# A decoder layer on eight cores: later token-row load, one more stage room, a single accumulator, compression in two blocks

**Profile.** The page is one execution under the profiler, slowest core; times in us unless marked ns, Lnnn a source line. Parts: engine busy times, 40 slices in busy tenths (PEclk is TensorE's granted clock), DMA queues, the critical chain, the costliest instruction groups (busy, mean ns, idle before and its releaser), DMA issues.

```text
span 924.8 us, 11882 instructions; the slowest of 8 cores (916.0 to 924.8 us)
## 1 busy us (share of the span) xinstructions
PE 893.6 (97%) x4169; PEld 696.7 (75%) x4169; DVE 744.3 (80%) x897; ACT 487.4 (53%) x657; POOL 32.0 (3%) x51
## 2 busy tenths in 40 slices
PE   7899999999999999999999999799999999999998
PEld 4556777766778788777777677688888888888886
DVE  2357888887888898788899779777877888989997
ACT  3222222225454613543533676767766777787784
POOL 1000000000005000000000110000000000000000
PEclk9999999999999999999999999878888889999999
DMA  8999998899999999988899699999999999999993
GB/s 265 335 318 334 323 328 280 271 303 313 311 280 282 327 333 330 306 255 268 245 336 326 215 339 318 339 322 341 321 340 320 341 319 339 318 342 325 335 331 125
DMA packets 79963, 284.30 MB, mean 307 GB/s; under 512 B 9205, under 2 KB 10485, under 8 KB 79135
## 3 DMA queue, kind: packets, MB, share of 16 engines
q1 hardware_dynamic: 79904, 283.54, 94.7%
HBM read 282.95 MB, written 0.55 MB: 307 GB/s over the span
## 4 chain that ended last, share of the span: by engine, by line
PE 78%; DVE 7%; DMA 6%; issue 4%; ACT 3%; SPq 2%; DVEq 0%; ACTq 0%
PE PS L682 23%; PE PS L684 22%; PE PS L683 22%; DMA stage<-in_ada 4%; DMA xk<-in_x_keys 2%; DVE wlo L1508 1%; PE PS L743 1%; DMA stage<-in_weights 1%; PE PS L1003 1%; PE PS L976 1%; DVE acc L1528 1%; PE PS L993 1%; PE PS L790 1%; PE PS L983 1%; PE PS L926 1%
## 5 line engine op out<-in xcount | busy, mean ns | idle before, releaser
L1167 ACT ACTIVATE whi<-stage 128x1024 fp32r<-128x1024 f32 (+1 forms) x181 | 187.5, 1039 | 195.4 <-PE PS L684 159.2
L1508 DVE TENSOR_TENSOR wlo<-stage,whi 128x1024 fp32r<-128x1024 f32 (+1 forms) x181 | 216.0, 1206 | 29.4 <-ACT whi L1167 20.3
L1508 DVE TENSOR_TENSOR wlo_x<-stage,whi_x 128x1024 fp32r<-128x1024 f32 x63 | 77.1, 1224 | 17.7 <-ACT whi_x L1167 13.3
L1508 DVE TENSOR_TENSOR wlo_y<-stage,whi_y 128x1024 fp32r<-128x1024 f32 x63 | 77.1, 1224 | 15.8 <-ACT whi_y L1167 12.2
L682 PE MATMUL PS<-hhi,whi 128*128 128x512 f32 x192 | 80.4, 419 | 0.0
L1518 DVE CUSTOM_DVE_ANT_0 stage<-stage,silu_row 128x1024 f32<-128x1024 f32 x64 | 77.7, 1244 | 2.3 <-DVE nv L1612 1.0
L1167 ACT ACTIVATE whi_x<-stage 128x1024 fp32r<-128x1024 f32 x63 | 66.7, 1059 | 17.3 <-PE PS L684 17.3
L684 PE MATMUL PS<-hhi,wlo 128*128 128x512 f32 x192 | 75.2, 392 | 0.0
L683 PE MATMUL PS<-hlo,whi 128*128 128x512 f32 x192 | 75.1, 391 | 0.0
L682 PE MATMUL PS<-whi,h2hi 128*128 128x512 f32 x176 | 72.8, 414 | 1.7 <-DVE wlo L1508 1.7
L1167 ACT ACTIVATE whi_y<-stage 128x1024 fp32r<-128x1024 f32 x63 | 66.7, 1058 | 13.6 <-PE PS L684 13.1
(11 more groups left out here) (385 smaller groups left out, 1821.5 us busy)
## 6 DMA issues: line engine op xcount, KB each, us to landing
stage<-in_weights SPq DMA_DIRECT2D x316, 512.0 KB, 18.8
stage<-in_ada SPq DMA_DIRECT2D x176, 512.0 KB, 12.0
stage<-in_w_first SPq DMA_DIRECT2D x32, 384.0 KB, 15.9
xk<-in_x_keys SPq DMA_DIRECT2D x4, 1024.0 KB, 11.2
stage<-in_w_cmp SPq DMA_DIRECT2D x8, 512.0 KB, 6.3
silu_row<-silu_d SPq DMA_DIRECT2D x1, 1024.0 KB
rel<-line_d SPq DMA_DIRECT2D x8, 128.0 KB, 7.6
x<-in_x_own SPq DMA_DIRECT2D x1, 1024.0 KB, 5.0
```

The costliest lines, as they stand in the source:

```text
L1167: f(whi[c][:, 0:width(c)], src[:, 0:width(c)], ACT.Copy).then_inc(w_hi, 1)
L1508: v.tensor_tensor(wlo[c][:, 0:n], src[:, 0:n], whi[c][:, 0:n].bitcast(F32), ALU.subtract).then_inc(w_lo, 1)
```

**Starting point.**

| | before |
|---|---|
| median of the timed runs | 925.43 us (925.3 to 925.55, 2 runs) |
| profiled execution, its own time | 926.48 us |
| span of its slowest core (core 1) | 924.8 us |
| spans of the 8 cores | 916.0 to 924.8 us |
| PE / DVE / ACT busy on core 1 | 97% / 80% / 53% |
| DMA, mean over the span | 307 GB/s |

**Reference program.**

```python
mod = (silu(c) @ ada_w + ada_b)[:, None, :]
sh1, sc1, g1, sh2, sc2, g2 = jnp.split(mod, 6, axis=-1)
h = rms_norm(x, norm1_gain) * (1 + sc1) + sh1
proj = h @ w_in
...                       # fq, fk, fv, ff, nq, nk, nv, ng = split(proj)
kc = rms_norm(compress_blocks(nk[:, :, 0], cmp_pos[0], cmp_w1[0], cmp_w2[0]), k_gain[0])
vc = compress_blocks(nv[:, :, 0], cmp_pos[1], cmp_w1[1], cmp_w2[1])
...                       # forgetting attention; sparse attention with three branches
x = x + g1 * (y @ w_out)
h2 = rms_norm(x, norm2_gain) * (1 + sc2) + sh2
x = x + g2 * ((silu(h2 @ ffn_w_gate) * (h2 @ ffn_w_up)) @ ffn_w_down)

def compress_blocks(kv, pos_emb, w1, w2):      # 31 overlapping blocks of 32 tokens
    ...
    return silu(flat @ w1) @ w2                # flat: 32 * 128 wide
```

**Change tried.** Five things are done together.

1. The load of `x1` (1 MB), issued behind chunk `WO + 7`, is issued behind chunk `WO + 17`, with the same wait for chunk `WO` to be used ahead of it; the load of the row `g2` goes from `WO` to `WO + 2`.
2. There is an eighth stage room for the whole kernel. The space comes from laying small tiles over each other (`hidx` on `hid`, `w2` and `probc` on others, `join` elsewhere).
3. The sums of modulation blocks 4 to 6 (`g1`, `g2`) use one accumulator in place of two that alternate. Each step then waits for the step just before it, and the addition of the halves (`ada_summed`) goes.
4. The half of `acc` so freed is a stage room from start to end; before, it was one until `FV0 + 8` and again from `WO + 5`. `RNK + 4096` is one more room from `FF + 5`.
5. The compression layer's four parts in each of two rounds of `FK0` run in one piece behind the round's last projection, in place of one between each two of them.

```diff
-NSTAGE = 7
+NSTAGE = 8
...
-        acc = at("acc", [P, 2, CHUNK], F32, RACC)
+        acc = at("acc", [P, CHUNK], F32, RACC)
...
-        rooms += [(RACC + 4096, 0, e(FV0 + 8), late, None), (RACC, e(FK0), e(FV0 + 8), late + 1, "facc"),
+        rooms += [(RACC + 4096, 0, end, own_signal + 2, None), (RACC, e(FK0), e(FV0 + 8), late + 1, "facc"),
...
-        rooms += [(RACC, e(WO + 5), end, more + 7, "acc"), (RACC + 4096, e(WO + 5), end, more + 8, "acc")]
+        rooms += [(RACC, e(WO + 5), end, more + 7, "acc")]
...
-        rooms += [(RNK, e(FF + 5), end, more + 12, "second norm")]
+        rooms += [(RNK, e(FF + 5), end, more + 12, "second norm"), (RNK + 4096, e(FF + 5), end, more + 8, "second norm")]
...
-                if kind == "split" and n == WO:
+                if kind == "split" and n == WO + 2:
                     sp.wait_ge(o_pe, NH)
                     sp.dma_start(g2[0:1, :], A["bias_g2"]).then_inc(bias_in, 16)
-                if kind == "split" and n == WO + 7:
+                if kind == "split" and n == WO + 17:
                     sp.wait_ge(w_used, WO)
                     sp.dma_start(x1[:, :], A["x_own"]).then_inc(xo_in, 16)
...
                 own(names[0], 2 * (i % 4), c + 1, ohi, olo)
-                if i in (2, 3):
-                    hidden(4 * (i - 2))
                 columns("fk0", c, (1,))
                 own(names[0], 2 * (i % 4) + 1, c + 2, ohi, olo)
-                if i in (2, 3):
-                    hidden(4 * (i - 2) + 1)
                 columns("fk0", c, (2, 3))
                 own(names[1], 2 * (i % 4), c + 3, ohi, olo)
-                if i in (2, 3):
-                    hidden(4 * (i - 2) + 2)
                 own(names[1], 2 * (i % 4) + 1, c + 4, ohi, olo)
                 squares(c + 4)
                 if i in (2, 3):
-                    hidden(4 * (i - 2) + 3)
+                    for part in range(4):
+                        hidden(4 * (i - 2) + part)
...
-                if k < 2:
+                if k == 0:
                     if b > 4:
                         dve.wait_ge(mod_pe, PAIRS + 1 + 2 * (b - 4))
-                    v.tensor_scalar(part, w, silu_c[:, k:k + 1], None, ALU.mult).then_inc(ada_acc, 1)
+                    v.tensor_scalar(acc[:, :], w, silu_c[:, k:k + 1], None, ALU.mult).then_inc(ada_acc, 1)
                 else:
-                    dve.wait_ge(ada_acc, op - 1)
-                    v.scalar_tensor_tensor(out=part, in0=w, scalar=silu_c[:, k:k + 1], in1=part,
+                    dve.wait_ge(ada_acc, op)
+                    v.scalar_tensor_tensor(out=acc[:, :], in0=w, scalar=silu_c[:, k:k + 1], in1=acc[:, :],
                                            op0=ALU.mult, op1=ALU.add).then_inc(ada_acc, 1)
...
-            def ada_summed(b):
-
-                dve.wait_ge(ada_acc, KT * (b + 1))
-                v.tensor_tensor(acc[:, 0, :], acc[:, 0, :], acc[:, 1, :], ALU.add).then_inc(ada_sum, 1)
```

More of the change, by code:

```diff
@@ L135, in stream @@
     return out
-NSTAGE = 7
-NSIGNAL = NSTAGE + 10 + 13 + 2
+NSTAGE = 8
+NSIGNAL = NSTAGE + 10 + 13 + 3
 ROUNDS_MORE = 8
@@ L318, in hybrid_layer @@
         gate, gate_c = small("gate", [P, 24]), small("gate_c", [P, NH])
-        w2 = small("w2", [P, 2, P])
         hid_at, hid = m, small("hid", [P, 2, P])
-        hidx, join = small("hidx", [P, 2, 2 * NCMP]), small("join", [P, 64])
-        hidk, hidv = small("hidk", [P, 2 * NCMP]), small("hidv", [P, 2, 4, NCMP + 1])
+        hidx = at("hidx", [P, 2, 2 * NCMP], F32, hid_at)
+        hidk, (hidv_at, hidv) = small("hidk", [P, 2 * NCMP]), (m, small("hidv", [P, 2, 4, NCMP + 1]))
         kc, kcsq = small("kc", [P, 2 * NCMP]), small("kcsq", [P, 2 * NCMP])
@@ L326, in hybrid_layer @@
         cb = at("cmp_bias_of", [P, NH, NCMP], F32, m - 1024)
+        w2 = at("w2", [P, 2, P], F32, m - 1024)
         slots4 = small("slots4", [P, 4])
-        probc = small("probc", [P, NH, NCMP + 1])
+        probc = at("probc", [P, NH, NCMP + 1], F32, hidv_at)
         cmax, csum = small("cmax", [P, NH]), at("csum", [P, NH], F32, t16_at)
@@ L331, in hybrid_layer @@
         o_sq = [at(f"o_sq{i}", [P, P], F32, hid_at + 512 * i) for i in range(2)]
+        join = at("join", [P, 64], F32, m + 128)
         halves, ssn, ssf = at("halves", [P, 8, 2], F32, m), at("ssn", [P, P], F32, own_at), small("ssf", [P, P])
@@ L390, in hybrid_layer @@
         bias_added = sem("bias_added")
-        ada_sum = sem("ada_summed")
         ada_used, first_sb = sem("ada_used"), sem("first_sb")
@@ L404, in hybrid_layer @@
             "q_squared", "q_ln", "q_factor", "q_scaled", "q_turned", "q_done"))
-        unf, hid_exp, hid_done, hidT_pe, hidT_done, kcv_pe, kc_copied, kc_sq, kc_ss, kc_ln, kc_r, kc_ready, \
+        unf, hid_done, hidT_pe, hidT_done, kcv_pe, kc_copied, kc_sq, kc_ss, kc_ln, kc_r, kc_ready, \
             vc_ready = (sem(n) for n in (
-                "unfolded", "hid_exp", "hid_done", "hidT_pe", "hidT_done", "kcv_pe", "kc_copied", "kc_sq",
+                "unfolded", "hid_done", "hidT_pe", "hidT_done", "kcv_pe", "kc_copied", "kc_sq",
                 "kc_ss", "kc_ln", "kc_factor", "kc_ready", "vc_ready"))
@@ L798, in modulation_sum @@
             def modulation_sum(b):
-                pe.wait_ge(ada_sum, b - 3)
                 pe.wait_ge(bias_added, b - 3)
@@ L803, in modulation_sum @@
                     o, cols = begin(f"ada{b}{i}"), slice(CW * i, CW * (i + 1))
-                    mm(o, ones[:, :], acc[:, 0, cols], start=True, stop=True).then_inc(mod_pe, 1)
+                    mm(o, ones[:, :], acc[:, cols], start=True, stop=True).then_inc(mod_pe, 1)
             pe.wait_ge(consts, 1)
@@ L1369, in hidden_exp @@
                 o = bank_of("hidT")[:, 0:P].rearrange("p (b n) -> p b n", b=2)[:, :, 0:2 * NCMP]
-                f(hidx[:, :, :], o, ACT.Exp, scale=-1.0).then_inc(hid_exp, 1)
+                f(hidx[:, :, :], o, ACT.Exp, scale=-1.0).then_inc(hid_done, 1)
             def square_x1(i):
@@ L1411, in _ @@
                 for b in range(2):
-                    if c == FK0 + 16 + 5 * b:
+                    if c == FK0 + 17 + 5 * b:
                         hidden_parts_out(b)
@@ L1513, in ada @@
                 b, k = divmod(op, KT)
-                part, w = acc[:, k % 2, :], src[:, :]
+                w = src[:, :]
                 if b < 4:
@@ L1778, in hidden_out @@
             def hidden_out():
-                dve.wait_ge(hid_exp, 1)
+                dve.wait_ge(hid_done, 5)
                 dve.wait_ge(consts, 3)
@@ L1862, in gate_bias @@
             def gate_bias(b):
-                dve.wait_ge(ada_sum, b - 3)
+                dve.wait_ge(ada_acc, KT * (b + 1))
                 dve.wait_ge(bias_in, 16 if b < 6 else 32)
                 row = g1[0:1, CHUNK * (b - 4):CHUNK * (b - 3)] if b < 6 else g2[0:1, :]
-                v.tensor_tensor(acc[0:1, 0, :], acc[0:1, 0, :], row, ALU.add).then_inc(bias_added, 1)
+                v.tensor_tensor(acc[0:1, :], acc[0:1, :], row, ALU.add).then_inc(bias_added, 1)
             def later_modulation(b):
@@ L1919, in _ @@
                         forget_parts(n)
-                if c == FK0 + 16:
+                if c == FK0 + 17:
                     unfolded(1)
@@ L1959, in _ @@
                 elif b is not None:
-                    ada_summed(b)
                     gate_bias(b)
@@ L2064, in _ @@
             then(g.tensor_tensor(join[:, :], ident[:, 0:64], ident[:, 64:128], ALU.add))
-            then(g.memset(hid[:, :, :], 0.0))
             then(g.memset(slots4[:, :], 1.0))
@@ L2071, in _ @@
             g.memset(hidv[:, :, :, :], 0.0).then_inc(consts, 1)
-            g.memset(probc[:, :, :], 0.0).then_inc(consts, 1)
+            g.memset(hid[:, :, :], 0.0).then_inc(consts, 1)
             masks()
```

**After the run.** Faster: a run takes 0.84% less time than it did.

In the paired comparison the changed kernel takes 0.9916 of the time before (95% interval 0.9903 to 0.9929): 917.8 to 919.4 us against a median of 926.1 us. In some executions one or more pairs of cores run at a granted TensorE clock of 0.81 for some 160 us, as cores 0 and 1 do in both profiled executions (926.5 us before, 931.8 us after) and cores 4 and 5 in the one before, so a core is compared only with cores of its kind.

A forecast was written before the change was run, and what follows sets the result against it. Throttled cores were taken as bound by TensorE, full-clock ones by transfers at 850:900. Transfer-bound cores gain about 7 us, the slowest core about 3 us, VectorE's 4 us cancels: 921 us, 80% range 911 to 930.

The forecast's parts named there:

- The cause of the gain: Ahead of the x1 load: SyncE's 19.5 us wait loses about 7.5 us of transfers; transfer-bound cores should end about 7 us earlier.
- Ten chunks later that wait should be nearly over: At the moved x1 load: the 19.5 us wait should be nearly over before SyncE comes to it.
- For the throttled cores earlier weights are worth nothing: Feed-forward on low-clock cores: PE never stands still, so they gain only from gaps before 600 us and the compression parts' place.
- The slowest core moves by about 3 us: End of the kernel: the slowest core was to move by about 3 us, against about 7 us for transfer-bound cores.
- Gains from the compression parts' new place: Before 600 us: throttled cores were to gain from the compression parts' new place; no separate size given.
- Two more rooms keep a little more ahead: Stage rooms for loaded weights: two more were to keep a little more ahead; no separate size given.
- VectorE's dependent chain: 42 accumulating steps of 1.28 us wait for one another: perhaps 0.1 us each, 4 us, given back by three dropped additions.
- The rival, that a low clock would last as long as the other cores stay busy: Throttled cores after 760 us: low clock 50 us longer, about 7 us lost, time 932 us; no separate chance given.

**Why the prediction was right in direction and range, and where it missed.**

**The cause of the gain: right, and shown.** The prediction held that SyncE's wait of 19.5 us ahead of the x1 load costs about 7.5 us of transfers, and that cores bound by transfers would end about 7 us earlier. With only the two loads moved later, the cores at full clock went from a median of 917.6 to 908.2 us. With the whole change they went to 909.9 us, and the paired ratio was 0.9916 (0.9903 to 0.9929). The main cause of the measured gain is this: the gap of 8 us in the transfers near 510 us, which the wait in SyncE's single queue made, is closed.

**"Ten chunks later that wait should be nearly over": not so.** SyncE still waits 10.3 us ahead of the load, about half of the 19.5 us before. The gap closed for another reason: ten more chunks had been issued ahead of the wait, and the DMA engines worked on them until it was over.

**The price of a chunk.** The place of the load gives a clean scale. In the kernel before, the full-clock cores took 924.0, 917.8 and 910.1 us with the load behind chunk 3, 7 and 12 of the output projection on one chip, and 917.6 and 908.2 us with it behind chunk 7 and 17 on another (there the row g2 moved too). The first two steps are 1.6 us and 1.5 us for a chunk of 0.52 MB, as 331 GB/s says (0.524 MB / 331 GB/s = 1.58 us); the last five chunks bring only 1.7 us in all (9.4 less 7.7 us), as the gap was nearly filled by then. The Trainium skill, HBM Reference, section Specifications (TRN2), puts a core's share at about 358 GB/s when both cores of a pair stream. The windows of 50 us between 550 and 900 us here, with a DMA share of 0.99 or more, hold 325 to 340 GB/s, below it.

**What sets the end once the gap is closed.** From the moment at which TensorE is through with the first chunk of the output projection, and the load of x1 goes out, a full-clock core needed 402.9 to 405.7 us to its end in the kernel before, with the transfers as the limit. With the whole change it needed 390.6 to 392.8 us, and TensorE is the limit for most of that: it is fully busy from 650 to 850 us, and only behind that do weights come late again at times (PE is busy for 47.9 to 48.7 of 50 us between 850 and 900 us, and makes 201 to 210 matmuls against 226 in the windows before). A core whose low clock lay behind that moment needed 407.1 to 409.1 us before and 407.6 to 407.9 us after.

**"For the throttled cores earlier weights are worth nothing": right for the cores that it was read from, wrong as a rule, and this step failed.** It came from one execution in which the lowered clock fell between 595 and 755 us, behind the load of x1. For such cores it held: in the execution profiled after the change, with the stretch from 602 to 762 us, they still needed 408 us from the load to the end. They even ended 4.4 and 7.0 us later, since TensorE came to the load 5.5 and 6.5 us later. But with a low clock ahead of the load, a core reaches it late and has the same 400 us of transfers to come. With all of the change but the later loads, one such core issued the load at 536.4 us and ended 401.6 us after that, at 938.0 us. With the later loads and the compression spread, four such cores issued it at 534.2 to 536.4 us and ended 389.8 to 391.8 us after that, at 924.5 to 928.1 us. So these cores gain from the closed gap what full-clock cores gain: the medians of all low-clock cores went from 937.3 to 927.8 us when the loads alone moved.

**"The slowest core moves by about 3 us": the term was sized too small.** It followed from the last step: the sum took the low-clock cores as the ones that end last and gave them 3 us, against 7 for the others. The interval of the ratio is 0.7 to 1.0%, 6.5 to 9 us of 925. Where no core had a low clock, the end was that of the slowest full-clock core, and it moved from 920.6 to 923.6 us down to 915.2 to 915.7 us. So 921 us was 3 us too high; the range held the time. That the number came this near is partly luck, as no kind of core moved by 3 us: full-clock cores gained 7.7 us in the median, and the cores that the sum was made for, with their low clock in the feed-forward, ended 4.4 and 7.0 us later.

**"Gains from the compression parts' new place": wrong in sign.** The compression parts run in one block cost 3.0 us: with the parts spread again and all else as changed, full-clock cores took 906.9 us against 909.9, and TensorE's idle time between 275 and 300 us, 3.1 to 5.6 us on the eight cores, was gone but for at most 0.9 us. SyncE stood 8.3 us, and then up to 9.8 us, before a compression chunk that was not yet used; with the parts spread the longest such wait was 6.0 us.

**"Two more rooms keep a little more ahead": small at best.** The rooms and the single accumulator together, beside the later loads and with the compression spread, stand at 906.9 us against 908.2 us for the later loads alone: 1.3 us, and no run tells rooms from accumulator. Without the later loads the rest of the change is a loss of 6.3 us (923.9 against 917.6 us). The changed kernel without the later loads comes to the first chunk of the output projection at 516.4 to 524.7 us on its full-clock cores (mean 520.7), and the transfers start again only then. With the loads alone moved TensorE comes there at 514.5 us in the mean, with the whole change but the compression spread at 515.8 us, and with the whole change at 519.9 us (one profiled execution each). So the blocks account for 4 to 5 of these 6 us; the 1 us left belongs to the rooms or the accumulator, and which of them was not run.

**VectorE's dependent chain: no cost seen.** The estimate was 0.1 us for each of 42 steps, 4 us in all. The step took 1.285 us in the median against 1.278, and over all 45 steps VectorE waited once for the step before, for 0.5 us.

**The rival, that a low clock would last as long as the other cores stay busy: fell.** On core 1 the granted clock in the windows before and after, full speed being 2.4 GHz:

```profile
750.00:760.00 10.00, 10.00 (x44) 8.30 (x43) 8.51 (x8) 7.35 (x9) 0.00 (x0) 0.89 1.00 284
760.00:770.00 10.00, 10.00 (x46) 8.29 (x45) 8.76 (x9) 8.01 (x8) 0.00 (x0) 1.00 1.00 339
```

```profile
750.00:760.00 10.00, 10.00 (x42) 8.34 (x41) 7.55 (x8) 6.87 (x8) 0.00 (x0) 0.81 0.98 333
760.00:770.00 10.00, 10.00 (x44) 8.27 (x43) 8.85 (x8) 7.72 (x9) 0.00 (x0) 0.95 1.00 306
```

Both stretches are about 160 us long (595 to 755 us before, 602 to 762 us after); the second one begins and ends some 7 us later. The full-clock cores stayed fully busy until 850 us after the change, not until 750, and the low clock did not wait for them. Why a pair gets it, in which runs, and when, stays open.

**What to carry to other kernels.**

A wait in the queue that issues all transfers is a barrier for the whole stream: its price is not its length (10.3 us emptied nothing here) but how long the DMA engines are empty, and each chunk that is put ahead of it buys back one chunk's time until that gap is full. As long as such a barrier empties the engines, more buffers ahead of it are worth little, and every delay of the engine it waits for is passed on to the end of the kernel. The end of a core less the time at which the barrier opened shows what limits the rest: here 403 to 406 us where the transfers did and 391 to 393 us where TensorE did for the most part. That it is alike on all full-clock cores proves nothing by itself, as it was so in both kernels; look for the gap in the transfers, and move the barrier by a few chunks to see whether the difference follows.

**What the runs showed of the hardware.**

Every stretch at a granted clock of 0.81 that a trace shows lasted about 160 us, wherever in the kernel it fell: it began at 595, 602, 80 or 325 us, in five executions. TensorE did 190 to 197 matmuls per 50 us of the feed-forward in it, against 224 to 226 outside; over 160 us that costs some 22 us of its time, an estimate from these counts. The low-clock cores of a kernel ended 17 to 20 us later than its full-clock cores in the median, on both chips of the experiments (925 to 944 against 907 to 924 us). Where the stretch lay behind the load of x1 in the kernel before, little of it showed, as the transfers were the limit of the other cores: 921.4 to 924.8 against 916.0 to 924.0 us in the profiled execution.

In windows of 50 us between 550 and 900 us a core never took more than 340 GB/s, but single slices of 1 us reached 438 GB/s (core 6 before, 518 us), right after its own gap:

```profile
GB/s 344 336 377 332 381 201 53 0 0 0 0 0 0 0 156 385 393 389 438 414 426 422 385 434 369 332 279 303 279 401 365 348 262 266 274 385 336 279 348 242
```
